# A one-core decoder layer: the input in column strips, three small pieces of work moved, and the last gate tile in two

## What was changed

The four parts:

- x is loaded in four strips of 256 columns, each followed by its weight half; the first weight half comes in two pieces over two queues, and its first piece is rounded by VectorE. Each strip's transposes stand between the products, and the ten-odd small loads come later in the queue. The fourth half now precedes the low-rank gate's product, and the gate's second matmuls follow the fifth half.
- The transposes of the later norms' weights move from ahead of the fourth half to beside the chunk sums.
- The rotation angles are computed by GpSimd instead of VectorE, with their loads on GpSimd's queue.
- The last gate tile's two pieces of 256 columns get a PSUM bank and an accumulation of their own, and are finished one after the other.

```diff
-WARM_UP = 9
+WARM_UP = (3, 2, 2)
+GATE_BANKS = [4, 5, 6, 7, 0]
...
 # loads
+            load_strip(0)
+            nc.sync.dma_start(mix_rows[:, :], g_mix.rearrange("(k p) -> k p", p=P)).then_inc(mix_in, 16)
+            nc.sync.dma_start(raw_slot(0, 2)[:, 1, :], first[:, 1, :]).then_inc(raw_ready[0], 16)
+            for b in range(1, STRIPS):
+                load_strip(b)
+                load(b, cols_half(w_in, 2 * b, GROUP_COLS[0]))
+            nc.sync.dma_start(w_ga[:, :, :], ...).then_inc(ga_in, 16)
+            load(H_GROUP[1], cols_half(w_in, 0, GROUP_COLS[1]))
...
 # ScalarE
+            nc.scalar.dma_start(raw_slot(0, 2)[:, 0, :], cols_half(w_in, 0, GROUP_COLS[0])[:, 0, :]).then_inc(first_raw, 16)
             nc.scalar.preload_act_table(ACT.Sin)
             act.wait_ge(gains_ready, 1)
             high_transposed(0, 0)
-            split(0)
+            act.wait_ge(raw_ready[0], 16)
+            nc.scalar.activation(w_hi[:, 0, NW:], w_raw[:, 0, NW:], ACT.Copy).then_inc(hi_done, 1)
             high_transposed(0, 1)
             split(1)
             high_transposed(0, 2)
+            split(2)
             high_transposed(0, 3)
-            split(2)
+            split(3)
+            split(4)
             act.wait_ge(ga_in, 16)
             act.wait_ge(ga_zeros, 1)
             nc.scalar.activation(ga_pack[:, :, 0:LOWRANK], w_ga[:, :, :], ACT.Copy).then_inc(ga_hi_ready, 1)
-            split(3)
...
+            split(5)
...
-            split(4)
+            split(6)
             act.wait_ge(trig_arg, 1)
             nc.scalar.activation(sin_t[:, :], angle[:, :], ACT.Sin).then_inc(trig_ready, 1)
             nc.scalar.activation(cos_t[:, :], turns[:, :], ACT.Sin).then_inc(trig_ready, 1)
             nc.scalar.preload_act_table_set("natural_log_exp_and_others")
             act.wait_ge(ms_ready, 1)
             rough_rsqrt(rs[:, 0:T], ms[:, 0:T], rough_ready)
-            split(5)
-
-            split(6)
...
 # VectorE: the angles leave (eleven operations), and the first half
+            dve.wait_ge(first_raw, 16)
+            nc.vector.tensor_copy(w_hi[:, 0, 0:NW], w_raw[:, 0, 0:NW]).then_inc(first_w_hi, 1)
+            dve.wait_ge(first_act_hi, 1)
+            first_low(0).then_inc(first_act_lo, 1)
...
-            for pieces in ([0], [1], [2], [3, 4]):
+            for i, (n, t, c0, c1) in enumerate(GATE_PIECES):
+                gt, columns = gate_tmp[:, n, t, c0:c1], slice(n * NW + c0, n * NW + c1)
+                dve.wait_ge(gate_done, i + 1)
+                link(nc.vector.tensor_tensor(gt, gt, e[:, t, columns], ALU.mult))
+                nc.vector.tensor_tensor(gt, gt, h[:, t, columns], ALU.add).then_inc(out_ready, 1)
...
 # GpSimd
+            pool.wait_ge(pos_in, 16 * T)
+            pool.wait_ge(inv_in, 16)
+            link(nc.gpsimd.tensor_copy(pos_f[:, :], pos_i[:, :]))
...
+            for part in (PI_A, PI_B, PI_C):
+                link(nc.gpsimd.tensor_scalar(sin_t[:, :], turns[:, :], -part, None, ALU.mult))
+                link(nc.gpsimd.tensor_tensor(angle[:, :], angle[:, :], sin_t[:, :], ALU.add))
...
+            nc.gpsimd.tensor_tensor(turns[:, :], turns[:, :], cos_t[:, :], ALU.subtract).then_inc(trig_arg, 1)
...
 # TensorE
+            warm_up(WARM_UP[1])
+            strip_transposes(0)
+            warm_up(WARM_UP[2])
+            pe.wait_ge(first_act_hi, 1)
+            pe.wait_ge(first_w_hi, 1)
+            first_terms(0, act_hi, w_hi, True)
+            pe.wait_ge(first_act_lo, 1)
+            first_terms(0, act_lo, w_hi, False)
+            strip_transposes(1)
...
-            first_product(0, 0, 0)
-            first_product(1, 0, 0, j=1)
-            w_in_half(2)
-
+            strip_transposes(2)
+            first_product(1, 0, 0, j=1, then=lambda: strip_transposes(3))
+            first_product(2, 0, 0, j=2)
+
+            w_in_half(3)
             pe.wait_ge(act_lo_ready, 4)
             pe.wait_ge(ga_lo_ready, 1)
...
-            w_in_half(3)
+            w_in_half(4)
             pe.wait_ge(ga_copied, 1)
             pe.wait_ge(a2_in, 16 * 2)
             for t in range(T):
                 mm = nc.tensor.matmul(ps[:, 5, t * 256:(t + 1) * 256], ga_T[:, t * P:(t + 1) * P], a2[:, :], start=True, stop=True)
             mm.then_inc(apre_done, 1)
-            for v in (4, 5, 6):
+            for v in (5, 6):
                 w_in_half(v)
...
+            for i in range(2, len(GATE_PIECES)):
+                gate_piece(i, range(4, KT)).then_inc(piece_done, 1)
```

More of the change, by code:

```diff
@@ L45 @@
 EPS = 1e-6
-WARM_UP = 9
+WARM_UP = (3, 2, 2)
+STRIP = 256
+STRIPS = D // STRIP
 HALF = 1024
@@ L75, with strip_place @@
 GATE_PIECES = [(0, 0, 0, NW), (0, 1, 0, NW), (1, 0, 0, NW), (1, 1, 0, NW // 2), (1, 1, NW // 2, NW)]
+GATE_BANKS = [4, 5, 6, 7, 0]
 T_BANK = [4, 4, 0]
+def strip_place(i, kt):
+    return (2, 0) if (i, kt) == (0, 1) else (T_BANK[i] + kt // 2, kt % 2)
 def build(nc, x, p, positions, g_mix, w_in, w_a2, b_a, g_gla, g_mq, g_mk, w_out, g_ffn, w_up, w_down,
@@ L185, in build @@
         hi_done, lo_done, half_used = sem("hi_done"), sem("lo_done"), sem("half_used")
-        x_in = [sem(f"x_in{t}") for t in range(T)]
+        x_in = [sem(f"x_in{b}") for b in range(STRIPS)]
         ga_in, p_in, a2_in, mix_in, rows_in, pos_in, inv_in, b_in, bc_in, ple_in = (
@@ L190, in build @@
         gains_T, gains_ready = sem("gains_T"), sem("gains_ready")
+        first_x_T = sem("first_x_T")
         x_T, act_hi_ready, act_lo_ready = sem("x_T"), sem("act_hi_ready"), sem("act_lo_ready")
         p_T, p_hi_ready, p_lo_ready = sem("p_T"), sem("p_hi_ready"), sem("p_lo_ready")
+        first_raw, first_act_hi, first_act_lo, first_w_hi, first_w_lo = (
+            sem(n) for n in ("first_raw", "first_act_hi", "first_act_lo", "first_w_hi", "first_w_lo"))
         ss_ready, ms_ready, rough_ready, rs_ready = sem("ss_ready"), sem("ms_ready"), sem("rough_ready"), sem("rs_ready")
@@ L241, in load @@
                 nc.sync.dma_start(raw_slot(v, src.shape[1]), src).then_inc(raw_ready[v % RAW], 16)
[L243 to L262, removed]
@@ L264, in _, with load_strip @@
-            for t in range(T):
-                nc.sync.dma_start(h[:, t, :], x[t * P:(t + 1) * P, :]).then_inc(x_in[t], 16)
-            for i, n0 in enumerate(GROUP_COLS):
+            def load_strip(b):
+                c = slice(b * STRIP, (b + 1) * STRIP)
+                nc.sync.dma_start(h[:, :, c], x[:, c].rearrange("(t p) n -> p t n", p=P)).then_inc(x_in[b], 16)
+            load_strip(0)
+            first = cols_half(w_in, 0, GROUP_COLS[0])
+            nc.sync.dma_start(mix_rows[:, :], g_mix.rearrange("(k p) -> k p", p=P)).then_inc(mix_in, 16)
@@ new lines, in _ @@
+            nc.sync.dma_start(raw_slot(0, 2)[:, 1, :], first[:, 1, :]).then_inc(raw_ready[0], 16)
+            for b in range(1, STRIPS):
+                load_strip(b)
+                load(b, cols_half(w_in, 2 * b, GROUP_COLS[0]))
+            nc.sync.dma_start(w_ga[:, :, :], w_in[:, C_GA:C_GA + LOWRANK].rearrange("(k p) n -> p k n", p=P)).then_inc(ga_in, 16)
+            load(H_GROUP[1], cols_half(w_in, 0, GROUP_COLS[1]))
+            for t in range(T):
+                nc.sync.dma_start(p_sb[:, t, :], p[t * P:(t + 1) * P, :]).then_inc(p_in, 16)
@@ new lines, in _ @@
+            for j in range(1, 4):
+                load(H_GROUP[1] + j, cols_half(w_in, 2 * j, GROUP_COLS[1]))
+            for r in range(2):
+                nc.sync.dma_start(a2[r * LOWRANK:(r + 1) * LOWRANK, :], w_a2).then_inc(a2_in, 16)
+            nc.sync.dma_start(g_mq_b[:, :], g_mq.partition_broadcast(P)).then_inc(bc_in, 16)
+            nc.sync.dma_start(g_mk_b[:, :], g_mk.partition_broadcast(P)).then_inc(bc_in, 16)
+            nc.sync.dma_start(b_a_b[:, :], b_a.partition_broadcast(P)).then_inc(b_in, 16)
@@ L267, in _ @@
+            nc.sync.dma_start(g_gla_b[:, :], g_gla.partition_broadcast(P)).then_inc(bc_in, 16)
+            nc.sync.dma_start(gain_rows[0:KT, :], g_ffn.rearrange("(k p) -> k p", p=P)).then_inc(rows_in, 16)
+            nc.sync.dma_start(gain_rows[KT:2 * KT, :], g_gate.rearrange("(k p) -> k p", p=P)).then_inc(rows_in, 16)
+            for i in range(2, 6):
                 if i == 5:
@@ L271, in _ @@
                 for j in range(4):
-                    load(H_GROUP[i] + j, cols_half(w_in, 2 * j, n0))
-                    if i == 0:
-                        small_loads(j)
+                    load(H_GROUP[i] + j, cols_half(w_in, 2 * j, GROUP_COLS[i]))
             for k in range(KT):
@@ L329, in high_transposed @@
             def high_transposed(i, b):
-                act.wait_ge(x_T, 4 * i + b + 1)
+                if (i, b) == (0, 0):
+                    act.wait_ge(first_x_T, 1)
+                else:
+                    act.wait_ge(x_T, 4 * i + b + 1)
                 for k in range(2):
+                    if (i, b, k) == (0, 0, 1):
+                        act.wait_ge(x_T, 1)
                     c = KT * i + 2 * b + k
```

(142 more changed lines are left out.)

9 lines of the change are left out of this document (3 added, 6 removed).

## The computation

```python
u = rms_norm(h, g_mix);  z = u @ W_in          # 1024 -> 3088 columns
a_pre = ga @ w_gla_a2 + b_gla_a;  log_a = log_sigmoid(a_pre) / 16
o_gla = rms_norm(gla_chunked(gq, gk, gv, log_a)) * silu(gg)
q, k = rope(rms_norm(mq), positions), rope(rms_norm(mk), positions)
o_moba = moba_attention(q, k, mv)
h = h + concat(o_gla, o_moba) @ W_out
h = h + square(relu(rms_norm(h, g_ffn) @ W_up)) @ W_down
gate = sigmoid(rms_norm(h, g_gate) @ W_gate)   # 1024 x 1024
h = h + gate * rms_norm(p @ W_pp, g_ple)
```

## Where the time went without the edit

| | |
|---|---|
| median of 3 runs | 335.29 us (334.58 to 335.44) |
| the profiled execution | 335.27 us, its span 333.5 us |
| TensorE busy | 326.1 us, 98% of the span |
| VectorE busy | 223.5 us, 67% |
| ScalarE busy | 183.1 us, 55% |
| GpSimd busy | 23.2 us, 7% |
| HBM read | 57.88 MB, 177 GB/s over the span |
| TensorE's share of the chain that ended last | 96% |

### Profiler output for the unedited kernel

How to read it: one execution, slowest core, us unless ns; L and a number is a source line. 1 busy time by engine, 2 the same in 40 slices (tenths; PEclk the granted TensorE clock), 3 DMA queues, 4 the chain that set the end, 5 groups by cost and what they waited for, 6 DMA issues and landing times.

```text
span 333.5 us, 4702 instructions
## 1 busy us (share of the span) xinstructions
PE 326.1 (98%) x1687; PEld 272.5 (82%) x1687; DVE 223.5 (67%) x318; ACT 183.1 (55%) x258; POOL 23.2 (7%) x33
## 2 busy tenths in 40 slices
PE   7999999999999999999999999999999999999994
PEld 3788888887888889988888888888888888888883
DVE  2788899576985488767546565575465655756853
ACT  3795965578555638634543445345434453645841
POOL 4032540000700000000000000000000000000000
PEclk9999999999999999999999999999999999999999
DMA  8797686743435362764655666556566555560012
GB/s 257 241 394 266 189 243 190 252 138 107 147 94 183 112 200 107 247 196 166 210 188 182 196 189 187 193 158 216 189 176 199 190 191 188 161 211 10 0 43 85
DMA packets 27326, 59.13 MB, mean 177 GB/s; under 512 B 3448, under 2 KB 4528, under 8 KB 27312
## 3 DMA queue, kind: packets, MB, share of 16 engines
q1 hardware_dynamic: 27296, 58.93, 54.9%
q10 hardware_dynamic: 16, 0.00, 0.0%
HBM read 57.88 MB, written 1.05 MB: 177 GB/s over the span
## 4 chain that ended last, share of the span: by engine, by line
PE 96%; DMA 2%; ACT 0%; DVE 0%; SPq 0%; issue 0%; DVEq 0%
PE ps L979 19%; PE ps L980 19%; PE ps L983 19%; PE ps L1247 16%; PE ps L1248 8%; PE ps L1226 3%; PE ps L1001 3%; DMA w_raw<-in_w_in 2%; PE ps L1007 1%; PE ps L1315 1%; PE ps L1314 1%; PE ps L1313 1%; PE ps L1160 1%; PE ps L1084 1%; PE ps L1109 1%; PE ps L1207 1%
## 5 line engine op out<-in xcount | busy, mean ns | idle before, releaser
L863 DVE TENSOR_TENSOR w_lo<-w_raw,w_hi 128x1024 fp32r<-128x1024 f32 x56 | 68.5, 1225 | 58.6 <-ACT w_hi L514 58.4
L514 ACT ACTIVATE w_hi<-w_raw 128x1024 fp32r<-128x1024 f32 x56 | 59.3, 1061 | 76.5 <-PE ps L1248 41.2
L560 DVE TENSOR_TENSOR w_lo<-w_raw,w_hi 128x1024 fp32r<-128x1024 f32 x50 | 63.0, 1271 | 26.0 <-ACT w_hi L305 25.8
L1247 PE MATMUL ps<-act_hl,w_hi 128*128 128x512 f32 x224 | 79.4, 398 | 0.0
L305 ACT ACTIVATE w_hi<-w_raw 128x1024 fp32r<-128x1024 f32 x50 | 52.6, 1058 | 35.6 <-PE ps L983 32.6
L1248 PE MATMUL ps<-act_hl,w_lo 128*128 128x256 f32 x224 | 62.9, 281 | 0.0
L979 PE MATMUL ps<-w_hi,mix_hi 128*128 128x512 f32 x160 | 62.7, 392 | 0.0
L980 PE MATMUL ps<-w_lo,mix_hi 128*128 128x512 f32 x160 | 62.4, 390 | 0.0
L1247 PEld LDWEIGHTS ps<-act_hl,w_hi 128*128 128x128 f32 x224 | 42.1, 188 | 10.4
L983 PE MATMUL ps<-w_hi,mix_lo 128*128 128x512 f32 x160 | 49.9, 389 | 0.0
L979 PE MATMUL ps<-w_hi,act_hl 128*128 128x512 f32 x108 | 43.6, 404 | 0.0
(11 more groups left out here) (223 smaller groups left out, 332.2 us busy)
## 6 DMA issues: line engine op xcount, KB each, us to landing
w_raw<-in_w_up SPq DMA_DIRECT2D x32, 512.0 KB, 4.2
w_raw<-in_w_down SPq DMA_DIRECT2D x32, 512.0 KB, 4.3
w_raw<-in_w_in SPq DMA_DIRECT2D x24, 512.0 KB, 5.5
w_raw<-in_w_out SPq DMA_DIRECT2D x8, 512.0 KB, 3.6
w_raw<-in_w_ple_gate SPq DMA_DIRECT2D x8, 512.0 KB, 4.3
h<-in_x SPq DMA_DIRECT2D x2, 512.0 KB, 3.8
w_raw<-in_w_ple_proj SPq DMA_DIRECT2D x2, 512.0 KB, 5.1
out<-z SPq DMA_DIRECT2D x3, 256.0 KB, 2.0
```

The lines of the kernel that those rows point to most:

```text
L514: nc.scalar.activation(w_hi[:, v % PAIRS, :], w_raw[:, v % RAW, :], ACT.Copy).then_inc(hi_done, 1)
L560: nc.vector.tensor_tensor(w_lo[:, v % PAIRS, :], w_raw[:, v % RAW, :], w_hi[:, v % PAIRS, :].bitcast(F32), ALU.subtract).then_inc(lo_done, 1)
L863: nc.vector.tensor_tensor(w_lo[:, v % PAIRS, :], w_raw[:, v % RAW, :], w_hi[:, v % PAIRS, :].bitcast(F32), ALU.subtract).then_inc(lo_done, 1)
L1247: nc.tensor.matmul(ps[:, nt, :], wh[:, k, u], act_hl[:, 2 * j + k, :, :], start=j == 0 and k == 0, stop=False)
```

## Expected

TensorE was taken to bound the kernel, with time to win only at the start, in small early gaps and behind the last matmul: 335.3 - 1.3 (start) - 0.7 (end) = 333.3 us, range 331.9 to 335.0.

## Measured

The edit cost 0.67% of the run time.

The kernel after took 337.38 us (median of 4 runs, 336.72 to 338.01), the kernel before 335.06 us beside it: a ratio of 1.0067, 95% interval 1.0053 to 1.0080. The change made the kernel slower by about 2.3 us. The profiled execution took 338.01 us, its span is 335.9 us.

The account below looks back on a forecast made before the run.

Parts of the forecast that it names:

- The first product near 5.5 us: At the start: first product near 5.5 us instead of 8.88, 3.4 us earlier, if data land at the earlier pace.
- Twelve transposes between the products cost 1.4 us: At the start: 12 transposes now between the products take back 1.4 us of the lead, leaving about 2 us.
- The gate's chain starts hardly more than a microsecond earlier: Ahead of the chunk sums: the norm's rough root stays behind ScalarE's sines, so the chain starts barely a microsecond earlier.
- A short new wait ahead of the chunk sums: On TensorE ahead of the chunk sums: a short new wait, not sized separately, alongside a start gain of 1.3 us.
- 0.7 us at the end: Behind the last matmul: 0.4 us on ScalarE and about 0.4 on VectorE leave the path, a gain of 0.7 us.
- The way to the slower side that was named: GpSimd's 15 angle operations, 0.45 us each, start late, hold sines, norm, gate's chain 4 us: 337.3 us; slower's chance 0.07.

## Afterwards

### Why the prediction was wrong

The forecast was 333.3 us with 331.9 to 335.0, and the kernel took 337.38 us. The main cause lies in the first 40 us and has two parts. TensorE waits 1.0 us for the low-rank gate's chain, because the first norm's root was put behind the later gate product on ScalarE. And TensorE runs at half pace for part of this stretch: at the start, behind a short and broken warm-up, and in some executions again behind that wait, where its clock falls. With the root put ahead of the gate product's copies the kernel took 335.68 us, with four more warm-up matmuls that close the gap it took 335.81 us, and with both 334.61 us, against 337.27 us unchanged and 335.15 us before the change.

The traces give the sizes. The query heads' transposes, behind that stretch, started at 42.41 us before the change. In an execution of the changed kernel without the clock's fall they started at 44.55 us, 2.14 us later: 1.15 us is the gate's chain, the wait included (from the copy of the gate's product to the chunk sums it took 10.9 us, and 9.74 us with the root moved), and the rest, about 1.0 us, is the start. In the first profiled execution they started 3.00 us later: again 1.15 us for the chain, 1.60 us for the clock's fall, and only about 0.25 us for the start.

- **"The first product near 5.5 us."** It came at 7.14 to 7.23 us. The forecast went by the pace at which data land and left out two things. The small row of the norm's weight now stands behind x's first strip in its queue, and its transpose came at 4.76 us; the gains, four transposes and two roundings follow it one after the other. And TensorE, idle for 2.05 us at that wait, still ran at the lower of its two paces: 0.43 us for a product of 512 columns (1.2 GHz), where the rest of the kernel has one every 0.23 us (2.4 GHz). With more warm-ups and no such gap the first product came at 6.35 us. This is the start's mis-sized term.
- **"Twelve transposes between the products cost 1.4 us."** Nearly: four take 0.35 us at full pace (11.98 to 12.33 us), twelve about 1.1. But at half pace four took 0.71 us (9.29 to 10.00 us). The second half's products began at 12.33 us in that execution of the changed kernel, at 11.61 us in the first profiled one, and at 11.73 before the change, where all transposes were done by then. The lead of 1.7 us at the first product was gone within one half.
- **"The gate's chain starts hardly more than a microsecond earlier."** This is the step that failed, and in sign: the chain began at 28.13 us instead of 26.65. ScalarE takes its instructions in the order in which they are written, and the copy of the gate's product, now one half later (22.43 us instead of 19.58), holds everything behind it: a weight half, the sines, a table load and the root (26.13 us instead of 23.27). Yet the root's own input was ready at about 21 us. The forecast saw the root behind the sines, but not that both stand behind the copy that the change moves. Putting the root ahead of that copy removed the wait.
- **"A short new wait ahead of the chunk sums."** It came, 1.01 us, and it was priced too low. A wait in this stage comes through to the end: in the kernel before, a wait of 1.57 us made in the same stage by two memsets came out as 1.96 us (0.19 us of it from a later first product). And the clock's fall, where it follows the wait, costs 1.60 us more; the forecast has no term for it.
- **"0.7 us at the end."** The tail behind the last matmul did shorten by that: it was 331.11 - 328.98 = 2.13 us to the last addition and became 333.70 - 332.28 = 1.42 us. The forecast left out the price. The pieces of 256 columns come every 0.12 us, not every 0.113, and from the last residual's first transposes to the end of the last matmul TensorE took 0.38 us longer (332.28 - 308.24 = 24.04 us, against 328.98 - 305.32 = 23.66 us). About 0.3 us was left, and about as much was lost outside the profile's span, where the changed kernel spends 2.0 to 2.2 us in each execution instead of 1.7 to 1.8. With the angles on VectorE again it is 1.7 to 1.8 us, so GpSimd's angles cost it; by what path no run shows.
- **The way to the slower side that was named**, GpSimd's angles holding the sines at a price of 337.3 us, met the measured time by accident only. GpSimd was indeed slow, 11.85 us for fifteen operations (12.20 to 24.05 us) instead of 6.75, but the sines started at 24.32 us behind the weight half that precedes them in ScalarE's order. With the angles on VectorE again the kernel took 337.29 us, with the same wait ahead of the chunk sums.

What stays open: moving the root gave 1.59 us in the medians and 1.15 us in the traces. The rest is not traced to a row; it may hold executions that the clock's fall would have made longer. That the late chain alone is enough to cost 1.6 us in the kernel before was not shown, since the kernel before with its chain set back by two memsets waited for a weight half instead. Whether the number of the warm-ups or the gap between them sets the start's pace was not separated.

With both losses removed the change is worth 0.5 us (334.61 against 335.15). In the profiled execution of that variant TensorE waits 1.41 us for the last strip of x, which points to the data as the next limit; no run tests it.

### What to carry to other kernels

When work on one engine is moved later, list what stands behind its result in the program order of the other engines: an operation whose inputs are long ready is held there as if it depended on the moved one. When a start is split so that the first product comes earlier, price what the first product needs down to the smallest load, and count the warm-up's gaps: products begun early at half pace can end no earlier than those begun late at full pace. When two executions of one kernel take the same time, compare them stage by stage all the same: here a slower start in one hid a clock's fall of 1.60 us in the other.

### What the runs showed of the hardware

TensorE's pace at the start went with its first matmuls. After eight warm-ups in 3.32 us and a gap of 0.38 us, four transposes took 0.60 us at 5.33 us. After three warm-ups and a gap of 2.05 us, four took 1.06 us at 5.79 us; later ones took 0.60 us at 8.96 us in one execution, and still 1.00 us at 9.29 us in another. The column of the granted clock in the profile reads 1.00 in all of these stretches, so the pace must be read from the spacing of equal matmuls: 0.43 us for 512 columns at the start and 0.23 us later. The Trainium skill, "TensorE: Matmul & The Clock Gate", section "What's actually happening", has the array at 1.2 GHz when idle or cold and at 2.4 GHz when busy or warm; the two spacings, nearly two to one, agree with it.

The fall to half clock in the first profile (0.52 granted in 35.8 to 39.1 us, products every 0.43 us) followed a wait of 1.0 us directly ahead of the small chunk sums. A second trace of the same kernel with the same wait has no fall, and neither has the kernel before with a 1.57 us wait made ahead of a product in the same stage. With the 1.0 us wait (the changed kernel as it is, with the angles on VectorE again, and with more warm-ups), 7 of 25 executions have a mean granted clock of 0.995, as the three traces with a fall have. Without it (the root moved, alone and with more warm-ups), none of 23 is under 0.998.

GpSimd's time for one operation varied threefold. The timeline of the kernel after has the same form at

```profile
18.49 0.53 POOL L965 TENSOR_SCALAR sin_t<-turns 128x128 f32<-128x128 f32 x1
...
19.62 1.23 DVE L579 TENSOR_TENSOR w_lo<-w_raw,w_hi 128x1024 fp32r<-128x1024 f32 x1 [1.07 <-ACT w_hi L316]
...
19.66 1.58 POOL L965 TENSOR_SCALAR sin_t<-turns 128x128 f32<-128x128 f32 x1
```

with VectorE's subtraction of two SBUF operands running beside the longer one. The Trainium skill, "SBUF — State Buffer", section "SBUF: two separate sides", says that such an operation and a reading GpSimd operation exclude each other on a shared port; the trace agrees, with 1.58 us against 0.53.
